# Four levels of a triangular inverse on 32x32 diagonal blocks, and two moved matrix units

**Trace summary.** How to read it: one execution, slowest core, us unless ns; L and a number is a source line. 1 busy time by engine, 2 the same in 40 slices (tenths; PEclk the granted TensorE clock), 3 DMA queues, 4 the chain that set the end, 5 groups by cost and what they waited for, 6 DMA issues and landing times.

```text
span 1993.7 us, 30396 instructions
## 1 busy us (share of the span) xinstructions
PE 1885.1 (95%) x12080; PEld 1666.1 (84%) x12080; DVE 1487.0 (75%) x2335; ACT 1073.9 (54%) x1753; POOL 223.7 (11%) x182
## 2 busy tenths in 40 slices
PE   6899999988999998999799989998999999989998
PEld 5899788788978887888699978887888789988887
DVE  4655699866567997888777777998787777776565
ACT  5534645564365456555644556445656654456554
POOL 0210111112001111111000001111111100001111
PEclk9999999989999999999899999999999999999999
DMA  5222689522339973555443348894445433344552
GB/s 222 97 107 106 254 342 356 187 104 88 106 110 357 355 277 138 232 211 211 190 149 110 147 169 315 344 362 182 175 174 190 169 127 128 119 178 148 190 186 89
DMA packets 53277, 383.80 MB, mean 193 GB/s; under 512 B 5904, under 2 KB 6032, under 8 KB 6928
## 3 DMA queue, kind: packets, MB, share of 16 engines
q1 hardware_dynamic: 53136, 381.86, 50.9%
HBM read 380.79 MB, written 1.05 MB: 192 GB/s over the span
## 4 chain that ended last, share of the span: by engine, by line
PE 76%; DVE 12%; ACT 6%; issue 4%; DMA 2%; POOL 0%; SPq 0%; DVEq 0%; ACTq 0%
PE quad L492 19%; PE quad L493 10%; PE quad L482 6%; PE quad L483 6%; PE quad L484 6%; PE works L504 4%; PE works L506 4%; PE works L505 4%; ACT w_hi L958 2%; DVE w_lo L1272 2%; DVE mx L1391 2%; DMA raw<-w 2%; DVE mx L1432 1%; PE works L663 1%; PE works L876 1%
## 5 line engine op out<-in xcount | busy, mean ns | idle before, releaser
L1272 DVE TENSOR_TENSOR w_lo<-raw,w_hi 128x1024 fp32r<-128x1024 f32 x572 | 700.5, 1233 | 239.0 <-ACT w_hi L958 237.7
L492 PE MATMUL quad<-h_two,w_hi 128*128 128x512 f32 x2112 | 750.8, 399 | 15.6 <-DVE h_two L1280 9.7
L958 ACT ACTIVATE w_hi<-raw 128x1024 fp32r<-128x1024 f32 x572 | 596.1, 1054 | 206.3 <-PE quad L493 89.9
L493 PE MATMUL quad<-h_two,w_lo 128*128 128x256 f32 x2112 | 594.0, 281 | 0.0
L492 PEld LDWEIGHTS quad<-h_two,w_hi 128*128 128x128 f32 x2112 | 398.1, 189 | 116.9 <-issue 19.7
L493 PEld LDWEIGHTS quad<-h_two,w_lo 128*128 128x128 f32 x2112 | 400.4, 190 | 1.9
L1773 POOL TENSOR_TENSOR g_lo<-hid,g_hi 128x256 fp32r<-128x256 f32 x140 | 177.6, 1270 | 1550.9 <-ACT g_hi L988 1550.9
L482 PE MATMUL quad<-h_two,w_hi 128*128 128x256 f32 x960 | 279.0, 291 | 6.1 <-DVE w_lo L1272 6.1
L483 PE MATMUL quad<-h_two,w_hi 128*128 128x256 f32 x960 | 273.3, 285 | 0.0
L484 PE MATMUL quad<-h_two,w_lo 128*128 128x256 f32 x960 | 273.2, 285 | 0.0
L482 PEld LDWEIGHTS quad<-h_two,w_hi 128*128 128x128 f32 x960 | 185.8, 194 | 9.5 <-issue 8.2
(11 more groups left out here) (404 smaller groups left out, 2355.6 us busy)
## 6 DMA issues: line engine op xcount, KB each, us to landing
raw<-w SPq DMA_DIRECT2D x294, 1024.0 KB, 4.9
mx<-w SPq DMA_DIRECT2D x64, 1024.0 KB, 7.0
par<-p_in SPq DMA_DIRECT2D x2, 1110.0 KB, 7.0
x<-x_in SPq DMA_DIRECT2D x1, 1024.0 KB, 6.6
mx<-bt_in SPq DMA_DIRECT2D x2, 512.0 KB, 5.7
out<-x SPq DMA_DIRECT2D x4, 256.0 KB, 2.5
con<-const_in SPq DMA_DIRECT2D x1, 780.0 KB, 4.6
par<-p_in SPq DMA_DIRECT2D x1, 225.0 KB, 6.8
```

Of the source, the lines that this page charges most:

```text
L492: mm(o, hi, h_two[:, kt, :, :], start=kt == 0, stop=False, skip_group_check=True)
L493: return mm(o[:, 0:T], lo, h_hi[:, kt, :], start=False, stop=kt == DT - 1, skip_group_check=True)
L958: f(w_hi[:, v % SLOTS, :], raw[:, chunk_of_unit[v] % RAWS, (v % 2) * UNIT:(v % 2 + 1) * UNIT], ACT.Copy).then_inc(s_hi_ready, 1)
L1272: v.tensor_tensor(w_lo[:, q % SLOTS, :], raw[:, chunk_of_unit[q] % RAWS, (q % 2) * UNIT:(q % 2 + 1) * UNIT], w_hi[:, q % SLOTS, :].bitcast ...
```

**Old kernel.**

| | before |
|---|---|
| median of three runs | 1993.72 us |
| profiled execution, its own time | 1995.55 us |
| its span in the profile | 1993.7 us |
| PE busy | 1885.1 us (95%) |
| DVE, ACT, POOL busy | 1487.0, 1073.9, 223.7 us |
| stretch 72 to 106 us (layer 0: roots, decays) | 34.00 us, PE busy 28.45, DVE 25.81, ACT 13.99, POOL 6.28 |
| stretch 106 to 171 us (layer 0: inverse) | 65.00 us, PE busy 65.00, DVE 33.73, ACT 26.34, POOL 7.26 |
| stretch 450 to 485 us (layer 1, as 72 to 106) | 35.00 us, PE busy 28.82, DVE 26.43 |
| stretch 485 to 551 us (layer 1, as 106 to 171) | 66.00 us, PE busy 66.00, DVE 34.16 |
| granted TensorE clock, the four stretches | 0.95, 0.97, 0.95, 0.97 of full speed |

**Reference program.**

```python
def chunk_gated_delta_rule(q, k, v, g, beta):
    ...
    lower = jnp.where(strict, jnp.einsum('bhncd,bhnmd->bhncm', k_beta, k) * decay, 0.0)
    a_mat = lower + jnp.eye(C)
    rhs = jnp.concatenate([v_beta, k_beta * jnp.exp(g)[..., None]], axis=-1)
    sol = lax.linalg.triangular_solve(a_mat, rhs, left_side=True, lower=True, unit_diagonal=True)
    ...            # scan over the chunks with sol, q, k and the decays

def hybrid_layer(...):
    proj = rms_norm(x, norm1_g) @ w_in
    ...            # short convolutions and silu; q and k are L2-normalised; delta rule; gated convolution
    x = x + concat([o_dn, o_sc]) @ w_out
    return x + (silu(h2 @ ffn_w_gate) * (h2 @ ffn_w_up)) @ ffn_w_down
```

**Patch.** Levels 0 to 4 no longer work on whole matrices. VectorE copies the four 32x32 diagonal blocks of each of the eight matrices into a compact tile, 128 partitions x (8 x 32), so that a level's `lvt` and `lvx` become 32 matmuls each, on one 32-row quarter of TensorE at a time, with the quarter changing from one to the next. `lvx` updates only `xt`, and VectorE's `transpose` makes `xi` from it; the step `level` (8 transposes on TensorE and two copies) is gone. GpSimd makes the four masked triangles at once, clears the full-size tiles, and in the step `lvt` 5 copies the blocks into them. In the list of steps, `lead` 3 stands in front of `nsum` 0 (the sums of q's squares), `lead` 4 in front of `nroot` 1 and `nrow` 1 (the broadcast of k's roots), and later units shift by about one place.

```diff
-     ("silu", 1), ("pair", 6), ("gsum", 0), ("lead", 2), ("pair", 2), ("nsum", 0), ("decay", 0), ("lead", 3), ("silu", 2),
-     ("pair", 3), ("lead", 8), ("silu", 3), ("pair", 8), ("lead", 9), ("nsum", 1), ("pair", 9), ("nroot", 1),
-     ("nrow", 1), ("lead", 4), ("kk", 0), ("nrow", 0), ("pair", 4), ("level", 0), ("kq", 0), ("lead", 5),
-     ("silu", 4), ("lvt", 1), ("tokk", 0), ("pair", 5), ("lvx", 1), ("lead", 10), ("silu", 5), ("lvt", 2),
-     ("pair", 10), ("lvx", 2), ("lead", 11), ("lvt", 3), ("pair", 11), ("lvx", 3), ("lead", 12), ("lvt", 4),
-     ("pair", 12), ("lvx", 4), ("lead", 13), ("lvt", 5), ("pair", 13), ("lvx", 5), ("tokv", 0), ("lead", 7),
+     ("silu", 1), ("pair", 6), ("gsum", 0), ("lead", 2), ("pair", 2), ("lead", 3), ("nsum", 0), ("decay", 0), ("silu", 2),
+     ("pair", 3), ("lead", 8), ("silu", 3), ("pair", 8), ("lead", 9), ("nsum", 1), ("pair", 9), ("lead", 4), ("nroot", 1),
+     ("nrow", 1), ("pair", 4), ("kk", 0), ("nrow", 0), ("lead", 5), ("silu", 4), ("kq", 0), ("pair", 5), ("lvt", 1),
+     ("tokk", 0), ("lead", 10), ("lvx", 1), ("silu", 5), ("pair", 10), ("lvt", 2), ("lead", 11), ("lvx", 2),
+     ("pair", 11), ("lvt", 3), ("lead", 12), ("lvx", 3), ("pair", 12), ("lvt", 4), ("lead", 13), ("lvx", 4),
+     ("pair", 13), ("lvt", 5), ("lead", 7), ("lvx", 5), ("tokv", 0),
...
-                elif kind == "level":
-                    for c in range(TT):
-                        pe.wait_ge(s_x0_done, 2 * L + c + 1)
-                        pe.wait_ge(s_lt_done, 2 * L + c + 1)
-                        for h, r, cols in heads(c):
-                            last = tr(work[c][:, cols], xi[:, r, :], ident)
-                        last.then_inc(s_pe_x0, 1)
                 elif kind == "lvt" and i < 5:
-                    for c in range(TT):
-                        pe.wait_ge(s_pool_lts, 8 * L + 2 * (i - 1) + c + 1)
-                        if i == 1:
-                            pe.wait_ge(s_x0_sb, 2 * (L + 1))
-                            pe.wait_ge(s_qk_done, 2 * (L + 1))
-                        else:
-                            pe.wait_ge(s_x_upd, 12 * L + 2 * (i - 2) + c + 1)
-                        for h, r, cols in heads(c):
-                            last = mm(work[2 * c][:, cols], lts[:, r, :], xt[:, r, :], start=True, stop=True)
-                        last.then_inc(s_pe_t, 1)
+                    pe.wait_ge(s_pool_lts, 4 * L + i)
+                    if i == 1:
+                        pe.wait_ge(s_x0_done, L + 1)
+                    else:
+                        pe.wait_ge(s_x_upd, 8 * L + i - 1)
+                    for r in range(8):
+                        for q in quarter:
+                            last = mm(work[0][q, 32 * r:32 * r + 32], lts_c[i - 1][q, r, :], xt_c[q, r, :],
+                                      start=True, stop=True)
+                    last.then_inc(s_pe_t, 1)
                 elif kind == "lvx" and i < 5:
-                    for c in range(TT):
-                        pe.wait_ge(s_t_sb, 12 * L + 2 * (i - 1) + c + 1)
-                        o = works[:, 2 * c + 1, :].rearrange("p (s r g b) -> p s r g b", s=2, r=HEADS, b=1 << i)
-                        for h, r, cols in heads(c):
-                            odd = tt[:, r, :].rearrange("p (g e b) -> p g e b", e=2, b=1 << i)[:, :, 1, :]
-                            even = xi[:, r, :].rearrange("p (g e b) -> p g e b", e=2, b=1 << i)[:, :, 0, :]
-                            mm(o[:, 0, h], xi[:, r, :], odd, start=True, stop=True)
-                            last = mm(o[:, 1, h], tt[:, r, :], even, start=True, stop=True)
-                        last.then_inc(s_pe_dx, 1)
+                    pe.wait_ge(s_t_sb, 8 * L + i)
+                    if i > 1:
+                        pe.wait_ge(s_xi_ready, 4 * L + i - 1)
+                    o = work[1][:, 0:P].rearrange("p (r g b) -> p r g b", r=8, b=1 << i)
+                    for r in range(8):
+                        for q in quarter:
+                            odd = tt_c[q, r, :].rearrange("p (g e b) -> p g e b", e=2, b=1 << i)[:, :, 1, :]
+                            last = mm(o[q, r], xi_c[q, r, :], odd, start=True, stop=True)
+                    last.then_inc(s_pe_dx, 1)
...
-                elif kind == "level":
-                    for c in range(TT):
-                        act.wait_ge(s_pe_x0, 2 * L + c + 1)
-                        f(xt[:, 4 * c:4 * c + 4, :], work[c][:], ACT.Copy).then_inc(s_x0_sb, 1)
+                elif kind == "lvt" and i < 5:
+                    act.wait_ge(s_pe_t, 8 * L + i)
+                    f(A["t"][:, 0:T], work[0][:, 0:T], ACT.Copy).then_inc(s_t_sb, 1)
                 elif kind == "lvt":
                     for c in range(TT):
-                        act.wait_ge(s_pe_t, 12 * L + 2 * (i - 1) + c + 1)
-                        if i < 5:
-                            dst, src = tt[:, 4 * c:4 * c + 4, :], work[2 * c][:]
...
-                        dve.wait_ge(s_lt_done, 2 * L + c + 1)
-                        v.tensor_tensor(xi[:, four, :], lt[:, four, :],
-                                        c_("m", 0, P).unsqueeze(1).to_broadcast([P, 4, P]), ALU.mult)\
-                            .then_inc(s_l0_masked, 1)
-                        dve.wait_ge(s_l0_masked, 2 * L + c + 1)
-                        v.scalar_tensor_tensor(xi[:, four, :], xi[:, four, :], -1.0,
-                                               ident.unsqueeze(1).to_broadcast([P, 4, P]), ALU.mult, ALU.add)\
-                            .then_inc(s_x0_done, 1)
+                    dve.wait_ge(s_lt_done, 2 * (L + 1))
+                    for q in quarter:
+                        v.tensor_copy(lt_c[q], lt[q, :, q]).then_inc(s_ltc_done, 1)
+                    dve.wait_ge(s_ltc_done, 4 * (L + 1))
+                    v.tensor_tensor(xi_c, lt_c, c_("m", 0, 32).unsqueeze(1).to_broadcast([P, 8, 32]), ALU.mult)\
+                        .then_inc(s_l0_masked, 1)
+                    dve.wait_ge(s_l0_masked, L + 1)
+                    link(v.scalar_tensor_tensor(xi_c, xi_c, -1.0, c_("idc").unsqueeze(1).to_broadcast([P, 8, 32]),
+                                                ALU.mult, ALU.add))
+                    v.transpose(xt_c, xi_c).then_inc(s_x0_done, 1)
...
+                elif kind == "lvx" and i < 5:
+                    dve.wait_ge(s_pe_dx, 8 * L + i)
+                    dve.wait_ge(s_x0_done, L + 1)
+                    odd = xt_c.rearrange("p r (g e b) -> p r g e b", e=2, b=1 << i)[:, :, :, 1, :]
+                    v.tensor_tensor(odd, odd, work[1][:, 0:P].rearrange("p (r g b) -> p r g b", r=8, b=1 << i),
+                                    ALU.subtract).then_inc(s_x_upd, 1)
+                    dve.wait_ge(s_x_upd, 8 * L + i)
+                    v.transpose(xi_c, xt_c).then_inc(s_xi_ready, 1)
                 elif kind == "lvx":
+                    if i == 5:
+                        dve.wait_ge(s_zeroed, 2 * (L + 1))
                     for c in range(TT):
-                        dve.wait_ge(s_pe_dx, 12 * L + 2 * (i - 1) + c + 1)
-                        if i < 5:
-                            four = slice(4 * c, 4 * c + 4)
-                            o = works[:, 2 * c + 1, :].rearrange("p (s r g b) -> p s r g b", s=2, r=HEADS, b=1 << i)
-                            odd, even = cols_of(xt[:, four, :], 1 << i, 1), cols_of(xi[:, four, :], 1 << i, 0)
-                            v.tensor_tensor(odd, odd, o[:, 0], ALU.subtract)
-                            v.tensor_tensor(even, even, o[:, 1], ALU.subtract).then_inc(s_x_upd, 1)
...
-                elif kind in ("kk", "lvt") and i < 4:
-                    lev = i + 1
-                    for c in range(TT):
-                        pool.wait_ge(s_lt_done, 2 * L + c + 1)
-                        if lev > 1:
-                            pool.wait_ge(s_pe_t, 12 * L + 2 * (lev - 2) + c + 1)
-                        v.tensor_tensor(lts[:, 4 * c:4 * c + 4, :], lt[:, 4 * c:4 * c + 4, :],
-                                        c_("m", lev * P, (lev + 1) * P).unsqueeze(1).to_broadcast([P, 4, P]), ALU.mult)\
+                elif kind == "kk":
+                    pool.wait_ge(s_ltc_done, 4 * (L + 1))
+                    for lev in range(1, 5):
+                        v.tensor_tensor(lts_c[lev - 1], lt_c,
+                                        c_("m", 32 * lev, 32 * lev + 32).unsqueeze(1).to_broadcast([P, 8, 32]), ALU.mult)\
                             .then_inc(s_pool_lts, 1)
+                    v.memset(A["xt"], 0.0).then_inc(s_zeroed, 1)
+                    v.memset(A["x"][:, 0:512], 0.0).then_inc(s_zeroed, 1)
+                elif kind == "lvt" and i == 5:
+                    pool.wait_ge(s_zeroed, 2 * (L + 1))
+                    pool.wait_ge(s_x_upd, 8 * L + 4)
+                    pool.wait_ge(s_xi_ready, 4 * (L + 1))
+                    pool.wait_ge(s_qdec_done, L + 1)
+                    for k, (dst, src) in enumerate([(xt[q, :, q], xt_c[q]) for q in quarter[2:]]
```

(85 more changed lines are left out.)

**Outcome.** The kernel now needs 1.1% less time.

The median after is 1972.92 us (four runs, 1967.95 to 1977.19) against 1995.93 us in the four runs of before; the ratio is 0.9887, with a 95% interval of 0.9853 to 0.9921. That is 22.6 us less at the ratio. The profiled execution took 1977.19 us with a span of 1975.4 us, so it is the slowest of the four, and its trace shows a little less gain than the median.

The account below looks back on a forecast made before the run. The prediction took TensorE to set the pace where the change acts, busy all 65.00 us from 106 to 171 us. Its terms, 28 + 6 - 2 = 32 us of gain, gave 1962 us, range 1949 to 1976 us.

Parts of the forecast that it names:

- cheaper matmuls: Inverse's four levels and level step: 22.4 us a layer removed, 8.2 us added, net about 28 us in two layers.
- the two moved units: Units moved into TensorE's waits for squares (2.4 us) and roots (2.7 us): 6 us counted of 10 in two layers.
- new small steps: VectorE and GpSimd steps of the blocks: mostly covered by units, 2 us subtracted for first block copies and transposes.
- the quarters overlap: In lvt and lvx, four quarters in turn take 16 ns an instruction, 1.0 us a half level, against 32 ns without overlap.
- The strongest way to end slower: No overlap, 10 us saved in all; lvt and lvx wait over 1 us at 16 steps: about 2005 us; slower 0.03.

**Why the gain came, and why it was smaller than forecast.**

The forecast was a gain of 32 us to 1962 us, made of 28 us from cheaper matmuls, 6 us from the two moved units and -2 us for new small steps. The kernel gained 22.6 us, to 1972.92 us, inside the range of 1949 to 1976 us. Two terms missed, in opposite directions; that the time still fell inside the range is partly luck. "The stretch" below runs from the gate sums (the step gsum, ahead of every moved step) to the first matmul of the scan.

**The main cause of the gain is the cheaper matmuls of levels 1 to 4.** A level's two halves, lvt and lvx, took 1.78 and 3.6 us on whole 128x128 matrices and take 0.68 and 0.66 us on 32x32 blocks. Four levels in two layers make 32 us, and the dropped transposes of the level step, 0.9 us a layer, another 2. With the blocks alone, in the old order of steps, the kernel took 1964.68 us, 1.49% or 29.7 us less than before; the stretch lost 33.8 us in both layers together (252.35 to 218.54 us), close to these 34 us. The kernel gained less because the code behind the stretch, which the change leaves alone, took longer: from layer 1's scan to the end that profile took 1452.7 us and the one before 1446.1 us, and the granted clock fell short of full clock by the worth of 33.7 us against 23.5 (the length of each 5 us window times one less its granted clock, summed). Why the clock fell more often there is open; the changed kernel's profile, 1452.4 us there, shows the same. It changes from execution to execution: another one of the kernel with the blocks alone had a mean granted clock of 0.981 and took 1960.26 us, where the profiled one had 0.975 and took 1965.79 us.

**That the quarters overlap was right, and their price was too high.** The forecast took 16 ns an instruction, from two quarters that alternate; four in turn took 0.68 us for 64, 10.5 ns. With the loops exchanged, so that eight matrices follow on one quarter, the same instructions took 29 ns and the kernel 1988.41 us, 15.5 us more. So most of the gain hangs on the order of the loops. At 16 ns the new matmuls were to cost 16 us in both layers; at 10.5 ns they cost 11 us, and that makes the 28 us of the forecast 34. The Trainium skill's page "TensorE: Matmul & The Clock Gate", in the section "The mechanism" of Part 3, states that a weight load overlaps matmuls in flight only if it goes to another row group. The two loop orders agree with it, 10.5 against 29 ns.

**New small steps: the subtraction of 2 us was about right for the blocks in the old order.** There one lvt waits 0.8 us a layer, 1.6 us in both, for VectorE's update of the level before it, and no other wait for the copies or transposes shows among TensorE's waits. VectorE's new transpose takes 0.45 us and stands under the units.

**The step that failed is the moved units, "so I count 6 us".** The new order is a loss. With the new blocks it took 1972.92 us against 1964.68 us in the old order, and 231.07 against 218.54 us in the stretch of both layers, 12.5 us more. The new order on the old whole matrices took 2000.49 us, 0.35% or 7 us more than before; part of that comes from the place that this kernel gives the step `level`, whose transposes wait 3.1 us in place of 0.3. Two things happened:

- The waits moved. The wait for q's squares (2.4 us) went and that for k's roots shrank from 2.7 to 1.0 us, but a unit put into one wait is missing behind it: kq, the products of k and q, then waits 3.2 us in place of 0.5 for VectorE's scaling of q. The unit `pair` 4, shifted with the others, went from behind kk (the products of k with itself) to in front of it, so VectorE convolves its result (89.96 to 92.67 us) ahead of its work on kk and of that scaling; with the blocks in the old order it does so behind them, from 95.02 us. The projection's units wait 5.4 us for split weights in layer 0, where the blocks in the old order wait 2.2 us. VectorE makes all of these in order, and TensorE only came sooner to where it is not done. The forecast saw VectorE at 25.81 of 34 us and still counted more than half of the waits as gained.
- The change shifted a third unit, `lead` 7, from behind tokv (v's transposes) to in front of lvx 5, and the forecast passed over it. Then no matrix unit stands between tokv and nsum 2 (the third sum of squares), and TensorE stands still for 2.2 us while VectorE copies v (8 copies). After it TensorE ran at half clock (1.2 GHz) for about 10 us, in both layers, and the steps from nsum 2 to the scan took 13.67 and 13.18 us at a granted clock of 0.63 and 0.66. With that unit alone put back the wait was gone, these steps ran at full clock in 9.02 and 9.03 us, and the kernel took 1961.89 us, 11.0 us less.

With `lead` 7 back, the new order and the old one are near each other: 1961.89 us [ratio 0.9820 to 0.9855] and 1964.68 us [0.9830 to 0.9871], while the stretch took 215.5 and 218.5 us in both layers together. So the two units that the change is named for, with the small shifts behind them, are worth some 3 us by the traces in place of the 6 us; the times don't settle it, as their intervals overlap. The loss of the order is mainly the third one.

**The strongest way to end slower** was that quarters do not overlap and every step waits over 1 us. The first half was tried by the exchanged loops, and even so the kernel stayed 0.3% under the time before. Of the second half one wait of 0.8 us a layer showed, with the blocks in the old order.

**What to carry to other kernels.**

Small matmuls of 32 rows should change their quarter from one instruction to the next: the same work cost 0.68 us against 1.84. In a list of steps that all engines follow, a filler unit moved forward leaves a hole where it was; read for each moved unit what stands behind its old place, and which engine must finish there. Price a new wait of TensorE by the wait and by the half clock behind it: here 2.2 us of waiting a layer, with over 4 us a layer lost at half clock behind it, came to 11 us in the kernel's time.

**What the runs showed of the hardware.**

- 64 float32 instructions on 32x32 tiles took 0.68 us with 32 columns and 0.66 us with 16: halving the columns saved almost nothing where the four quarters alternate, and no more on one quarter after another (1.84 and 1.82 us).
- After each group of small matmuls the first product of the next unit takes 0.31 us in the chain, where others take 0.12; behind the 128x64 matmuls of the kernel before it took 0.17 us. The chain after, 60 to 160 us:

```profile
112.95 0.68 PE works L755 x50
113.63 0.31 PE quad L489
116.69 0.66 PE works L766 x54
117.35 0.31 PE quad L489
```

  The Trainium skill's page "TensorEngine Tiling (Array Packing)", under "Key Properties", states that changing the tiling mode drains TensorE; these rows agree, with about 0.2 us each.
- In the profile after, TensorE stopped for 1.22 us in the middle of one lvx group with nothing shown to wait for ("issue"), and from 126 to 130 us the granted clock was 0.57. It happened once in the eight lvx groups of the two layers, and not in the other kernels' traces read here; its cause is open.
- The half-clock stretches behind a wait differ in length: from 98 to 104 us, behind the wait at kq, the granted clock was 0.72, worth 1.7 us, but about 10 us at half clock followed the wait before nsum 2, where TensorE then had the sums (128x1 results), the 64x64 matmuls of lvt 6 and one unit to do. The same steps, from nsum 2 to the scan, show what the wait does. In the three kernels that wait 2.3 us before them they took 12.1 to 13.7 us at a granted clock of 0.63 to 0.72. In the three with a unit there and no wait they took 10.4 us at 0.84 (the kernel before, and the blocks in the old order) or 9.0 us at 1.00 (the new order with `lead` 7 back). So the wait, or the lack of the unit that fills it, prolongs the half clock. Why two of the three kernels without the wait fell to half clock for part of these steps, and one did not, is open.
